# Both gate projections of a hybrid retention and attention block as two 1024-column phases with seven block products

## The edit

Both gate projections leave the iterations (six groups of 512 columns in a retention iteration, four in an attention iteration) and become two phases: the retention gates behind the retention iterations, the attention gates behind the attention iterations. Each has two groups of 1024 columns with two seven-product steps. The late steps of the last iteration run on inside the phase that follows. The x rows are copied into the banks ahead of the first output group as well as of the second. The merged strips are turned by DMAs that GpSimd issues.

```diff
-RET_ITS, RET_G = 2, 8
-DIFF_ITS, DIFF_G = 4, 5
+RET_ITS, RET_G = 2, 6
+DIFF_ITS, DIFF_G = 4, 4
...
-PAIRED = (U_UP, U_OUT)
+PAIRED = (U_RET_GATE, U_UP, U_DIFF_GATE, U_OUT)
+PAIRED_FIRST = (G_RET, 0, G_DIFF, 0)
+RET_GATE, UP, DIFF_GATE, OUT = range(4)
...
-    own, shared = (4, 5, 6, 7), (0, 1, 2, 3)
-    return (own, shared) if group % 2 == 0 else (shared, own)
+    lower, upper = (4, 5, 0, 1), (2, 3, 6, 7)
+    return (lower, upper) if group in (0, 2, 4, 7) else (upper, lower)
...
@@ sync
-            def turn_mixed(j, b):
-                if j:
-                    sp.wait_ge(mt_lo_ready, 2 * j)
-                turn(b, tail_turns(j), rot[:, b, :].rearrange("p (i e) -> p i e", i=STRIPS), P)
...
@@ gpsimd
+            for j in range(GROUPS_D):
+                for b in range(BLOCKS):
+                    if j:
+                        pool.wait_ge(mt_lo_ready, 2 * j)
+                    pool.wait_ge(squares_ready[b], tail_turns(j) + 1)
+                    for i in range(STRIPS):
+                        rows = slice(i * SQUARE, (i + 1) * SQUARE)
+                        pool.dma_start(rot[:, b, i * P:(i + 1) * P],
+                                       squares_t[rows, b, :].rearrange("c (j e) -> c j e", j=STRIPS)) \
+                            .then_inc(merged_turned[b], 16)
...
@@ scalar
+                if group in (first_group(RET_GATE), first_group(DIFF_GATE)) and u == SEVEN_AT[0]:
+                    for b in range(BLOCKS):
+                        act.wait_ge(filled[6 + b], (ret_high(RET_ITS, 0) if group == 0 else diff_high(DIFF_ITS, 0)))
                 act.activation(v_hi[:, :, :], weight_sums(group)[:, :, :], ACT.Copy).then_inc(sum_hi_ready, 1)
...
+            def gates(group):
+                dst = mixed if phase_of(group) == RET_GATE else gate
+                for i in range(SUMS):
+                    b, j = pair_blocks(group)[i]
+                    act.wait_ge(own_drained, SUMS * group + i + 1)
+                    act.activation(dst[:, b, j * COLS:(j + 1) * COLS], shared_part(group, i), ACT.Sigmoid,
+                                   scale=x_rstd[:, b:b + 1]).then_inc(gates_ready, 1)
...
+            for q in range(FIRST, U_END):
+                if q + AHEAD < U_END:
+                    split_hi(q + AHEAD, (q + AHEAD) % UNITS)
+                for it in range(RET_ITS):
+                    ret_step(it, q - U_RET - it * RET_UNITS)
+                for it in range(DIFF_ITS):
+                    diff_step(it, q - U_DIFF - it * DIFF_UNITS)
...
                 for j in range(GROUPS_D):
-                    if s == tail_step(j, 4, 9):
+                    if q == U_TAIL + tail_step(j, 5, 10):
                         read_mt_hi(j, 0)
                         read_mt_hi(j, 1)
...
+                if q == U_OUT - 1:
+                    act.wait_ge(own_drained, SUMS * first_group(OUT))
+                    x_to_banks(first_group(OUT))
+                if q == U_OUT + KT - 2:
+                    act.wait_ge(shared_drained, LAST_GROUP)
+                    x_to_banks(LAST_GROUP)
...
@@ vector
+                if s == 49:
+                    read_v_lo(it * 4 + 2, 2, 1)
+                if s in (45, 46, 52, 53):
+                    m = {45: 0, 46: 1, 52: 2, 53: 3}[s]
...
+                    norm_head(m, it * 4 + m, m * V, ret_high(it, 2 + m // 2), ret_turns(it, 2 + m // 2))
...
@@ tensor
-                    if s in (43, 51):
+                if s in (43, 50):
+                    for m in range(2 * (s // 50), 2 * (s // 50) + 2):
+                        for b in range(BLOCKS):
+                            pe.wait_ge(drained[2 * (m // 2) + b], ret_low(it, 3))
+                        pe.wait_ge(drained[6 + m % 2], ret_high(it, 2 + m // 2))
+                        pe.wait_ge(keys_lo_ready, it * 4 + (m + 1))
+                        weights_by_v(bank[6 + m % 2], m % 2, m * V, 0, 1, 2) \
+                            .then_inc(filled[6 + m % 2], 1)
...
+                if s == 34:
+                    for a in range(2):
+                        for b in range(BLOCKS):
+                            pe.wait_ge(drained[2 + b], diff_kv(it, 2))
...
+            def shared_free(group, late):
+                shared = pair_banks(group)[1]
+                if group in (first_group(RET_GATE), first_group(DIFF_GATE)):
+                    low, high = (ret_low(RET_ITS, 0), ret_high(RET_ITS, 0)) if group == first_group(RET_GATE) \
+                        else (diff_kv(DIFF_ITS, 0), diff_high(DIFF_ITS, 0))
+                    for bk in shared[2:] if late else shared[:2]:
+                        pe.wait_ge(drained[bk], high if late else low)
...
                     pair_unit(n0 + k, k, own, t_hi, t_lo)
+                    small_products(n0 + k)
                     if k % KU == 0 and k // KU - 1 in SEVEN_AT:
+                        if k // KU - 1 == SEVEN_AT[0]:
+                            shared_free(group, True)
                         seven_by_sums(group, k - KU, own, shared, t_hi, t_lo)
```

More of the change, by code:

```diff
@@ L443, in weight_sums @@
         def weight_sums(group):
[L445 to L448, removed]
+            first = (group % PAIR_GROUPS) * PAIR_COLS
+            return (mixed[:, :, PAIR_COLS:], zs[:, :, :], gate[:, :, PAIR_COLS:], mixed[:, :, first:first + PAIR_COLS])[phase_of(group)]
         def weight_sum(group, i):
@@ L570, in _ @@
                     if n == U_TAIL + 9:
-                        for b in range(BLOCKS):
-                            sp.wait_ge(drained[6 + b], diff_uses_high(DIFF_ITS, 0))
+                        sp.wait_ge(gates_ready, 2 * SUMS * PAIR_GROUPS)
                         sp.dma_start(final_w, final_norm_w.rearrange("(a n) -> a n", a=1).broadcast_to([P, D])) \
@@ L814, in _ @@
                 split_hi(n, n)
[L816 to L851, removed]
-                        read_ot_hi(s - 49, it * 4 + (s - 49), ret_turns(it, 2))
-                    if s == 48:
-                        read_v(n0 + 47, 2, 1)
-                    if s in (57, 58):
-                        read_ot_hi(s - 55, it * 4 + (s - 55), ret_turns(it, 3))
-                    if s == 56:
-                        sigmoid_gate(n0 + 55, 0, mixed, it * (2 * COLS))
-                    if it == RET_ITS - 1 and s == 60:
-                        for a in range(N_SEVEN):
-                            round_token_sums(0, a)
@@ new lines, in ret_step @@
+            def ret_step(it, s):
+                n0 = U_RET + it * RET_UNITS
+                if it == 0 and s in (10, 11):
+                    square_x(s - 10)
+                if s in (ROTATE_Q + 4, ROTATE_Q + 5):
+                    b = s - (ROTATE_Q + 4)
+                    round_strips(right_hi, right_strips(b), b, ret_turns(it, 0), right_hi_ready)
+                if s in (ROTATE_K + 4, ROTATE_K + 5):
+                    b = s - (ROTATE_K + 4)
+                    round_strips(left_hi, left_strips(b), b, ret_turns(it, 1), left_hi_ready)
+                if s == 22:
+                    copy_left(1)
+                if s == 24:
+                    act.wait_ge(x_norm_step, X_NORM_STEPS)
+                    sigmoid_z(n0 + 23, 0 if it else 4, 0)
+                if s == 32:
+                    sigmoid_z(n0 + 31, 2, 1)
+                if s in (36, 37):
+                    for m in range(2):
+                        act.wait_ge(drained[6 + m], ret_high(it, 1) + 1)
+                    read_keys_hi(s - 36, scores_t(s - 36), keys_hi(s - 36))
+                if s in (46, 47):
+                    act.wait_ge(filled[6 + s - 46], ret_high(it, 2) + 1)
+                    read_keys_hi(s - 46, scores_t(s - 44), keys_hi(s - 46))
+                if s == 40:
+                    read_v(n0 + 39, 0, 0)
+                if s in (44, 51):
+                    for m in range(2 * (s // 51), 2 * (s // 51) + 2):
+                        squares(m, ret_high(it, 2 + m // 2))
+                if s in (49, 50):
+                    read_ot_hi(s - 49, it * 4 + (s - 49), ret_turns(it, 2))
+                if s == 48:
+                    read_v(n0 + 47, 2, 1)
+                if s in (56, 57):
+                    read_ot_hi(s - 54, it * 4 + (s - 54), ret_turns(it, 3))
@@ new lines, in diff_step @@
+            def diff_step(it, s):
+                n0 = U_DIFF + it * DIFF_UNITS
+                if s == 41:
+                    for a in range(2):
+                        read_ot_hi(a, it * 2 + a, diff_turns(it, 3))
+                if s in (DIFF_ROTATE_Q + 4, DIFF_ROTATE_Q + 5):
+                    b = s - (DIFF_ROTATE_Q + 4)
+                    round_strips(left_hi, left_strips(b), b, diff_turns(it, 0), left_hi_ready)
+                if s == DIFF_ROTATE_Q + 6:
+                    copy_left(0)
+                if s in (DIFF_ROTATE_K + 4, DIFF_ROTATE_K + 5):
+                    b = s - (DIFF_ROTATE_K + 4)
+                    round_strips(right_hi, right_strips(b), b, diff_turns(it, 1), right_hi_ready)
+                if s in (24, 26):
+                    a = (s - 24) // 2
```

(129 more changed lines are left out.)

686 lines of the change are left out of this document (296 added, 390 removed).

## The computation

```python
xn = rmsnorm(h, norm_w[l], NORM_EPS)
proj = xn @ w_in[l]
(rq, rk, rv, rz, dq, dk, dv, dz, g_ret, g_diff) = jnp.split(proj, SPLIT_POINTS, axis=-1)
...
o_ret = rmsnorm(retention(rq, rk, rv), None, NORM_EPS) * jax.nn.silu(rz)
o_diff = rmsnorm(diff_attention(dq, dk, dv, lam), subln_w[l], SUBLN_EPS) * (1.0 - lam_init) * jax.nn.silu(dz)
mixed = (jax.nn.sigmoid(g_ret) * (o_ret @ w_ret_up[l])
         + jax.nn.sigmoid(g_diff) * (o_diff @ w_diff_up[l]))
h = h + mixed @ w_out[l]
return rmsnorm(h, final_norm_w, NORM_EPS)
```

## Baseline

| | before |
|---|---|
| median of 3 runs | 1091.44 us (1089.77 to 1091.87) |
| the profiled execution's own time | 1090.99 us |
| span of its profile | 1089.1 us |
| PE busy | 1077.8 us (99%), 4864 matmuls |
| DVE busy | 744.9 us (68%) |
| ACT busy | 543.0 us (50%) |
| POOL busy | 36.4 us (3%) |
| mean granted TensorE clock | 0.997 |
| 24 matmuls of 128x512 in steady running, start to start | 5.44 us (600.20 to 605.64) |

### One profiled run, no edit

One profiled execution on the slowest core, in us unless ns is written; L12 is line 12 of the kernel. 1 busy time (PEld: TensorE's weight loads), 2 busy tenths in 40 slices (PEclk: granted clock), 3 DMA queues, 4 the chain that ended last, 5 costly groups with the idle time before them and its releaser, 6 DMA issues.

```text
span 1089.1 us, 13206 instructions
## 1 busy us (share of the span) xinstructions
PE 1077.8 (99%) x4864; PEld 897.1 (82%) x4864; DVE 744.9 (68%) x924; ACT 543.0 (50%) x701; POOL 36.4 (3%) x57
## 2 busy tenths in 40 slices
PE   9999999999999999999999999999999999999997
PEld 8888888888888888888888888888888888888785
DVE  6685575485567688866766776676757675677796
ACT  6554455344455544444653465446444654444454
POOL 0100000000000000000100001000200020000000
PEclk9999999999999999999999999999999999999999
DMA  9877667666666565767576757676676667676743
GB/s 330 302 246 223 177 198 208 195 196 211 193 187 198 187 224 169 226 197 231 170 210 193 229 176 207 204 209 192 201 219 203 205 189 250 218 244 202 257 162 135
DMA packets 133985, 227.98 MB, mean 209 GB/s; under 512 B 14496, under 2 KB 40864, under 8 KB 133408
## 3 DMA queue, kind: packets, MB, share of 16 engines
q1 hardware_dynamic: 133632, 226.86, 67.8%
q10 hardware_dynamic: 288, 0.27, 0.1%
HBM read 210.84 MB, written 2.10 MB: 196 GB/s over the span
## 4 chain that ended last, share of the span: by engine, by line
PE 95%; DVE 2%; issue 1%; DMA 1%; ACT 1%; SPq 0%; DVEq 0%; POOL 0%; POOLq 0%; ACTq 0%
PE bank L1565 26%; PE bank L1567 26%; PE bank L1566 26%; PE bank L1572 4%; PE bank L1573 4%; PE bank L1574 4%; PE bank L1642 1%; PE bank L1641 1%; PE bank L1640 1%; DVE w_lo L1068 0%; DMA raw<-w_out_dram 0%; PE bank L1537 0%; SPq L511 0%; PE bank L1541 0%; PE bank L1520 0%
## 5 line engine op out<-in xcount | busy, mean ns | idle before, releaser
L1068 DVE TENSOR_TENSOR w_lo<-raw,w_hi 128x1024 fp32r<-128x1024 f32 x364 | 449.3, 1240 | 300.3 <-ACT w_hi L714 299.9
L714 ACT ACTIVATE w_hi<-raw 128x1024 fp32r<-128x1024 f32 x364 | 385.4, 1060 | 464.9 <-PE bank L1567 398.7
L1565 PE MATMUL bank<-w_hi,xt_hi 128*128 128x512 f32 x1136 | 443.8, 391 | 0.0
L1567 PE MATMUL bank<-w_hi,xt_lo 128*128 128x512 f32 x1136 | 442.6, 390 | 0.0
L1566 PE MATMUL bank<-w_lo,xt_hi 128*128 128x512 f32 x1136 | 442.5, 390 | 0.0
L1567 PEld LDWEIGHTS bank<-w_hi,xt_lo 128*128 128x128 f32 x1136 | 213.4, 188 | 44.5
L1565 PEld LDWEIGHTS bank<-w_hi,xt_hi 128*128 128x128 f32 x1136 | 213.4, 188 | 43.7 <-DVE w_lo L1068 0.2
L1566 PEld LDWEIGHTS bank<-w_lo,xt_hi 128*128 128x128 f32 x1136 | 213.4, 188 | 43.5
L1567 PE MATMUL bank<-w_hi,ot_lo 128*128 128x512 f32 x128 | 49.9, 389 | 0.0
L1565 PE MATMUL bank<-w_hi,ot_hi 128*128 128x512 f32 x128 | 49.8, 389 | 0.0
L1566 PE MATMUL bank<-w_lo,ot_hi 128*128 128x512 f32 x128 | 49.8, 389 | 0.0
(11 more groups left out here) (184 smaller groups left out, 855.1 us busy)
## 6 DMA issues: line engine op xcount, KB each, us to landing
raw<-w_in_dram SPq DMA_DIRECT2D x284, 512.0 KB, 4.2
raw<-w_ret_up_dram SPq DMA_DIRECT2D x32, 512.0 KB, 4.6
raw<-w_diff_up_dram SPq DMA_DIRECT2D x32, 512.0 KB, 4.9
raw<-w_out_dram SPq DMA_DIRECT2D x32, 512.0 KB, 4.6
rot<-squares_t SPq DMA_DIRECT2D x96, 64.0 KB, 2.4
zs<-squares_t SPq DMA_DIRECT2D x48, 64.0 KB, 2.2
normed<-squares_t SPq DMA_DIRECT2D x48, 64.0 KB, 2.2
raw<-w_in_dram SPq DMA_DIRECT2D x8, 256.0 KB, 5.5
```

Source lines behind the costliest of these rows:

```text
L714: act.activation(w_hi[:, s, :, :], raw[:, s, :, :], ACT.Copy).then_inc(hi_ready, 1)
L1068: dve.tensor_tensor(w_lo[:, s, :, :], raw[:, s, :, :], w_hi[:, s, :, :].bitcast(F32), ALU.subtract) \
L1565: pe.matmul(bank[bk][:, :], hi, w_hi[:, s, kk, :], start=k == 0, stop=False)
L1567: return pe.matmul(bank[bk][:, :], lo, w_hi[:, s, kk, :], start=False, stop=k == KT - 1)
```

## Forecast, written ahead of the run

TensorE was taken to bound the kernel, busy 1077.8 us of 1089.1. The terms summed as 1091.4 - 5.4 - 3 + 8.2 + 2 + 1 = 1094.2, stated as 1093 us, range 1084 to 1099.

## Measured

The edit cost 1.6% of the run time.

| | before | after |
|---|---|---|
| median | 1090.69 us (4 runs) | 1108.74 us (4 runs, 1105.84 to 1110.59) |
| ratio to before | | 1.0163, 95% interval 1.0136 to 1.0189 |
| profiled execution, its span | 1090.99, 1089.1 us | 1107.82, 1106.0 us |
| PE matmuls | 4864 | 4840 |
| DVE busy | 744.9 us | 800.5 us |

A forecast was written before the change was run, and what follows sets the result against it.

The forecast's parts named there:

- Matmuls removed: In the two gate phases, eight seven-product steps each drop three matmuls: 24 at 0.227 us, 5.4 us saved.
- The two value waits: At the start of both gate phases, TensorE waits about 2.1 us each for the last retention and attention values.
- The two waits for banks 6 and 7: Behind unit 6 of both gate phases, draining these banks before the sum products costs about 2 us, twice.
- The output wait: In the output projection, 4.3 us possibly removed as GpSimd needn't wait behind weight loads; 3 us credited.
- The copies of x: Copying x into four banks one unit ahead of the output phase adds about 1 us.
- The clock: A lowered clock behind some of the four gate-phase waits adds about 2 us.
- 11 created: Costs added: 8.2 us for four gate-phase waits, about 2 for lowered clock, about 1 for copying x.
- a little taken off: Some of the waits may shrink by order, so the sum of 1094.2 us was stated as 1093.
- The sign: For the whole kernel, slower than before by over 0.2%, chance 0.53; faster by over 0.2% had 0.30.

## Afterwards

### Why the prediction was wrong

**The main cause.** The change is slower because the late steps of each phase now meet the seven-product steps and splits of the next in the written order of ScalarE and VectorE, and TensorE stands at eight places for them. These waits and the slower clock behind some of them cost 25.3 us where 4.3 us were lost before. Moving four steps by one to eight units, with every product left as it was, brought the kernel from 1108.7 to 1092.9 us, level with the kernel before (1.0010, 0.9998 to 1.0021). It is not faster in spite of 24 matmuls less, as 11.2 us of such losses are left in it.

**Matmuls removed, 5.4 us: the count is shown, the price follows from it.** The profile has 4840 matmuls instead of 4864, and their spacing in steady running is unchanged (24 of them in 5.44 us, 600.01 to 605.45 us).

**The two value waits: mechanism right, one of two sizes.** The prediction had the rests of the last attention and retention values stand behind the split of the first seven-product step on VectorE, so that TensorE waits 2.1 us for each. Behind retention it was 2.3 us. Behind attention it was 4.0 us, because VectorE was already behind, with token-sum rests and with weight sums whose load came late. With nothing but the rests put in front of the split the losses fell from 2.3 to 0.8 and from 5.4 to 2.3 us, and the kernel took 1102.7 us.

**The two waits for banks 6 and 7: right in size.** Before the sum products behind unit 6 of a gate phase TensorE needs these two banks, which the last head norms still have to empty. About 2 us each were predicted, with no row for the 9.5 us of work that gave it; 2.3 and 1.4 us came. With the first seven-product step two units later all value and bank waits went, 13.1 us by the trace, but 8.0 us were gained, as two units between the seven-product steps instead of four brought ten waits for weight rests, where the change had two.

**The output wait: this step failed.** In the output projection of the kernel before, TensorE waits 2.6 us for the last strips of the merged block, which a DMA turns. The prediction took the SyncE queue, where that DMA was issued late, for the cause and credited 3 us to GpSimd issuing it. The rows of the kernel before don't bear that out: VectorE, which makes the part that TensorE waits for, was busy with the rest of the weight sums (2.29 us) until 1021.7 us and then stood only 0.65 us for the strips. So about 0.65 us could be saved. GpSimd did issue at once, but the same change moved the read of the strips one step later, which put a weight rest of 1.22 us more in front of them on VectorE, and the wait became 3.0 us. The diff showed the step number, and the prediction didn't follow it to the end. With the read two steps earlier on ScalarE and VectorE, GpSimd still issuing, TensorE had no wait there and the kernel took 1104.7 us.

**The copies of x: this step failed in size.** Ahead of the output projection ScalarE copies x into four banks. About 1 us was predicted for it; 2.6 us of wait and 1.5 us of slower clock came. The copies stand behind a rounding of token sums that itself waited 1.26 us for VectorE. One step earlier, the wait was gone and the kernel took 1103.1 us.

**Left out.** The prediction had nothing in the retention up-projection, where 2.6 us went. The exponential of the lambda terms now runs just before a split and the sigmoids of the last gates. ScalarE stood 3.64 us for VectorE's lambda products in front of it, which held up that split by about 2.1 us (by estimate from the same stretch of the kernel in which the exponential had moved), and 1.28 us of table load came on top before the next split. In the kernel with the exponential eight units later, beside three other moved steps, this wait was gone too. Nor had the prediction the 0.8 us in the attention gates or the 2.0 us of gaps under 0.1 us each. About 1 us of these is slower clock behind the attention values; the cause of the rest stays open.

**The clock.** About 2 us of slower clock was allowed for behind four waits; 4.8 us came behind the new waits of all places together by gaps over 0.1 us, and about 1 us more in the smaller gaps, besides 1.7 us in the output projection, where the kernel before had as much. Which waits a slow stretch follows is not settled by these runs.

In sum, the prediction had a net of 2 us: 5.4 and 3 saved, 11 created, a little taken off. The measured span has 5.4 saved, nothing at the output wait, and 20.6 us created at the other places. The sign and the kind of cause were right, the time fell outside the range. The largest gaps, slower clock included: 3.3 us of a saving that didn't come, 3.3 us at the attention values, 3.1 us at the copies of x, 2.6 us in the up-projection.

### What to carry to other kernels

Where TensorE is busy 99% of the time, a few matmuls saved are worth less than one misplaced step: here 5.4 us against waits of 1.4 to 4.0 us each. When a phase is put behind another, write down for each engine the steps of both in their new order around the seam, with durations, and follow every step to the moment at which TensorE needs it, those whose step number the diff shifts by one too. A DMA that lands late costs only what the next engine in the chain really waits for it: ScalarE waited 2.31 us here and VectorE 0.65. An exchange of two operations in an engine's order is the cheapest experiment on such a wait, since it leaves the load as it is.

### What the runs showed of the hardware

The granted clock doesn't answer to the length of a wait alone. In the change, a wait at 288.8 us lost 2.3 us and the next matmuls ran at full rate: the granted clock was 1.00 from 288.6 to 291.6 us. In the kernel that differs only in the copies of x, some 700 us later, the same wait of 2.3 us was followed by a dozen matmuls of 256 columns that started 0.21 us apart instead of 0.12. The granted clock was 0.50 over the same stretch, the 1.2 GHz level, and that cost about 1.4 us:

```profile
288.69 0.55 PE L1688 MATMUL bank<-v_hi,ot_hi 128*128 128x256 f32 x1 [2.14 <-DVE v_lo L1171]
...
289.25 0.42 PE L1690 MATMUL bank<-v_hi,ot_lo 128*128 128x256 f32 x1
289.47 0.41 PE L1688 MATMUL bank<-v_hi,ot_hi 128*128 128x256 f32 x1
```

Likewise a wait of 3.0 us at unit 12 of the output projection was followed by 1.7 us of slower clock in the profile of the change and by none in that of the kernel with the copies of x moved. The Trainium skill, "TensorE: Matmul & The Clock Gate", section "Part 1: The HAM clock gate (the "warmup" mystery)", says that the chip's observation of activity runs free of the kernel, so its effect varies with the run. These traces fit that, though the two compared are not of one and the same kernel.

GpSimd took 4.31 us to issue eight DMAs of 64 KB, 0.55 us each, and each of them landed 2.0 to 2.5 us behind its issue.
